# First expert's rows picked out on TensorE from SBUF; weight slabs no longer held for the scatter

### What does this kernel compute?

```python
logits = h @ w_router                       # (288, 8)
top_v, top_i = lax.top_k(logits, 2)
combine = sum(softmax(top_v)[..., None] * one_hot(top_i, 8))
for e in range(8):
    out = out + combine[..., e:e + 1] * swiglu(h, w_up[e], w_down[e])   # hidden width 3584
```

### What does the change do?

Expert 0's rows no longer go through DRAM. DVE makes, for each block of tokens, a one-hot operand `first_pick` of 96 columns: a token's row holds a one in the column of its slot in expert 0. TensorE multiplies the token rows in SBUF by it, eight feature groups by three token blocks (summed in PSUM) by four strips, into PSUM banks 2 and 4, and ACT copies the two banks into `hg[0]`. The wait on line 769 is gone. Experts 1 to 7 still go through the scatter and the table; ACT loads expert 1's rows as soon as the scatter has landed. The reduce of the counts moves ahead of `rank2`, and the wait for the `xrow` copies moves behind the new products.

```diff
@@ -197,6 +197,7 @@
         hraw = view(arena, 3456, KT * CAP)
         htok = view(arena, 6912, 3, D)
         htokv = view(arena, 6912, 3, 4, KT * 32)
+        first_pick = view(arena, 5376, TT, CAP)
         xrow = [xT[:, :, :].rearrange("p k t -> p (k t)")[:, D * b:D * b + D] for b in range(2)]
         xrow.append(view(arena, 5888, D))
         ylo = [eslot[0][:, 0:D], eslot[0][:, D:2 * D], eslot[1][:, 0:D]]
@@ -219,6 +220,7 @@
         slot_row = two(7).bitcast(I32)
         hi_7, hi_at = arena[:, 10284:10287], arena[:, 10287:10290]
         slot_early, slot_late = arena[:, 10290:10293].bitcast(I32), arena[:, 10293:10296].bitcast(I32)
+        lo_0, rank_0 = arena[:, 10302:10305], arena[:, 10305:10308]
         lo_a, lo_b = arena[:, 10296:10299], arena[:, 10299:10302]
         route = arena[:, 9984:10592]
         rcount = arena[0:1, 10764:10768]
@@ -555,7 +557,7 @@
 
 
 
-        LOOP = dict(m_hgT=1, m_slab=21, m_exp=2 * TT, m_gated=2 * TT, m_hid=2 * TT, m_hidT=2 * TT, m_y=2)
+        LOOP = dict(m_slab=21, m_exp=2 * TT, m_gated=2 * TT, m_hid=2 * TT, m_hidT=2 * TT, m_y=2)
         loop_signals = {name: sem(name) for name in LOOP}
         loop_raised = dict.fromkeys(LOOP, 0)
         (w_router_in, rounds_ready, dve_loop, top_apart, top_exp, chosen_ready, router_x, router_sq, token_rstd) = map(
@@ -565,9 +567,11 @@
          pool_step) = map(
             sem, ("x_seeded", "tok_half0", "tok_half1", "slots_ready", "x_scattered", "x_here", "y_out", "y_added",
                   "out_stored", "pool_step"))
+        tok_scaled, picked, gathered, first_here, row_turned = map(
+            sem, ("tok_scaled", "picked", "gathered", "first_here", "row_turned"))
         lo_here = [sem(f"lo_here{b}") for b in range(3)]
         hi_here = [sem(f"hi_here{b}") for b in range(3)]
-        NDVE = 9
+        NDVE = 10
 
         def lat(name, it, k):
 
@@ -765,8 +769,6 @@
                             sp.wait_ge(*eslab_used(it, n - MRING))
                         else:
                             sp.wait_ge(*eslab_used(it - 1, n - MRING + len(eslabs)))
-                        if e == 0 and n == 4:
-                            sp.wait_ge(x_scattered, 96 * (r + 1))
                         if kind == "d":
                             src = down_v[:, e, k0:k0 + nk, :]
                         else:
@@ -927,7 +929,9 @@
             pool.wait_ge(tok_half0, 3)
             for b, (t0, n) in enumerate(BLK):
                 half = htokv[0:n, b, :, 0:P]
-                step(gp.tensor_tensor(half, half, t_rstd[0:n, b:b + 1].unsqueeze(2).to_broadcast([n, 4, P]), ALU.mult))
+                gp.tensor_tensor(half, half, t_rstd[0:n, b:b + 1].unsqueeze(2).to_broadcast([n, 4, P]), ALU.mult
+                                 ).then_inc(tok_scaled, 1)
+            pool.wait_ge(tok_scaled, 3)
             pool.wait_ge(tok_half1, 3)
             pool.wait_ge(x_seeded, 64)
             last_row = pool.alloc_register("last_row")
@@ -1707,15 +1711,26 @@
                 ins = put(acc[0:1, 32:32 + NEXP], ones[0:n, 0:1], chosen[0:n, b, :], False, b == 2)
             close_bank(ins, ("rank", 0))
             turn_rows(2)
-            for b in range(3):
-                for k in range(2):
-                    pe.wait_ge(*drained(("xrow", b, k)))
             pe.wait_ge(*drained(("htok", 2, 1)))
             pe.wait_ge(*drained(("rank", 0)))
             gate_bank, up_bank, y_bank = (0, 1, 2), (3, 4, 5), (6, 7)
+            first_bank = (2, 4)
             end = pe.alloc_register("pe_rounds")
 
             with pe.Fori(0, end) as r:
+                pe.wait_ge(tok_scaled, 3)
+                pe.wait_ge(tok_half1, 3)
+                pe.wait_ge(picked, 3 * r + 3)
+                for k in range(KT):
+                    for b, (t0, n) in enumerate(BLK):
+                        for q in range(4):
+                            ins = put(bank[first_bank[k // 4]][32 * q:32 * q + 32, CAP * (k % 4):CAP * (k % 4) + CAP],
+                                      htokv[0:n, b, q, 32 * k:32 * k + 32], first_pick[0:n, b, :], b == 0, b == 2)
+                    if k % 4 == 3:
+                        ins.then_inc(gathered, 1)
+                for b in range(3):
+                    for k in range(2):
+                        pe.wait_ge(*drained(("xrow", b, k)))
                 for e in range(NEXP):
                     it = expert(r, e)
 
@@ -1748,7 +1763,10 @@
                                               t == 0 and b % 2 == 0, t == 27)
                         ins.then_inc(*lup("m_slab"))
 
-                    pe.wait_ge(*lat("m_hgT", it, 1))
+                    if e == 0:
+                        pe.wait_ge(first_here, 2 * r + 2)
+                    else:
+                        pe.wait_ge(row_turned, 7 * r + e)
                     pe.wait_ge(*lat("m_gated", it - 1, 2 * TT))
                     for n in range(4):
                         slab_product(n, gate_bank)
@@ -2178,9 +2196,13 @@
                     act.dma_start(dst, yb[32 * q:32 * q + 32, :, :]).then_inc(y_out, 16)
 
             with act.Fori(0, end) as r:
+                for i in range(2):
+                    act.wait_ge(gathered, 2 * r + i + 1)
+                    fn(hg[0][:, :, 4 * i:4 * i + 4, :].rearrange("p f k t -> p k f t"),
+                       bank[(2, 4)[i]][:, 0:4 * CAP].rearrange("p (k f t) -> p k f t", k=4, f=TT), ACT.Copy
+                       ).then_inc(first_here, 1)
                 act.wait_ge(x_scattered, 96 * (r + 1))
-                act.wait_ge(*lat("m_hgT", expert(r, 0) - 1, 1))
-                load_rows(0)
+                load_rows(1)
                 for e in range(NEXP):
                     it = expert(r, e)
 
@@ -2191,8 +2213,8 @@
                         for b in range(TT):
                             fn(ex[:, b, :], bank[b][:, 0:f], ACT.Tanh, scale=0.5).then_inc(*lup("m_exp"))
 
-                    if e < NEXP - 1:
-                        act.wait_ge(*lat("m_hgT", it, 1))
+                    if 0 < e < NEXP - 1:
+                        act.wait_ge(row_turned, 7 * r + e)
                         load_rows(e + 1)
                     gate_exp("A")
                     gate_exp("B")
@@ -2824,6 +2846,7 @@
             step(tt(pick, iota[:, 0:NEXP].unsqueeze(1).unsqueeze(1).to_broadcast([P, 3, 2, NEXP]),
                     order2.unsqueeze(3).to_broadcast([P, 3, 2, NEXP]), ALU.is_equal))
             step(ve.tensor_scalar(first_slot, order2, float(CAP), OFF_END - 1, ALU.mult, ALU.add))
+            step(ve.tensor_scalar(lo_0, order2[:, :, 0], 0.0, None, ALU.is_equal))
             step(ve.tensor_scalar(hi_7, order2[:, :, 1], float(NEXP - 1), OFF_END, ALU.is_equal, ALU.mult))
             e1, den, p1, p2 = (rw[:, i, :] for i in range(4))
             step(tt(e1, top[:, :, 1], top[:, :, 0], ALU.subtract))
@@ -2845,14 +2868,23 @@
                 ins.then_inc(slots_ready, 1)
                 dve.wait_ge(slots_ready, done)
 
+            def pick_first(step):
+
+                step(tt(rank_0, rank2[:, :, 0], lo_0, ALU.mult))
+                for b, (t0, n) in enumerate(BLK):
+                    ve.tensor_scalar(first_pick[0:n, b, :].rearrange("p (f t) -> p f t", f=TT),
+                                     iota[0:n, 1:CAP + 1].rearrange("p (t f) -> p f t", f=TT), rank_0[0:n, b:b + 1], None,
+                                     ALU.is_equal).then_inc(picked, 1)
+
             key = ("rank", 0)
             dve.wait_ge(*filled(key))
             step(tt(prod[:, 0:2], psum(key)[:, 0:16].rearrange("p (b e) -> p b e", b=2).unsqueeze(2)
                     .to_broadcast([P, 2, 2, NEXP]), pick[:, 0:2], ALU.mult))
             step(tt(prod[0:TS, 2], psum(key)[0:TS, 16:24].unsqueeze(1).to_broadcast([TS, 2, NEXP]), pick[0:TS, 2], ALU.mult))
+            empty(ve.tensor_reduce(rcount[:, 0:1], psum(key)[0:1, 32:32 + NEXP], AX.X, ALU.max), key)
             step(ve.tensor_reduce(rank2, prod, AX.X, ALU.add))
+            pick_first(step)
             to_slots(step, 1)
-            empty(ve.tensor_reduce(rcount[:, 0:1], psum(key)[0:1, 32:32 + NEXP], AX.X, ALU.max), key)
             step(ve.tensor_scalar(rcount[:, 1:2], rcount[:, 0:1], float(CAP), 1.0, ALU.is_gt, ALU.add))
             step(ve.scalar_tensor_tensor(rcount[:, 2:3], rcount[:, 0:1], 2.0 * CAP, rcount[:, 1:2], ALU.is_gt, ALU.add))
             ins = ve.tensor_copy(rounds, rcount[:, 2:3])
...
@@ -2891,12 +2923,11 @@
                     ins.then_inc(dve_loop, 1)
                     dve.wait_ge(dve_loop, r * NDVE + order[0])
 
-                def turn_expert(it, e):
-
-                    dve.wait_ge(x_here, 64 * (it + 1))
-                    ve.transpose(hg[e % 2].rearrange("p b k t -> p (b k t)"), hraw).then_inc(*lup("m_hgT"))
-
-                turn_expert(expert(r, 0), 0)
+                def turn_expert(e):
+
+                    dve.wait_ge(x_here, 64 * (7 * r + e))
+                    ve.transpose(hg[e % 2].rearrange("p b k t -> p (b k t)"), hraw).then_inc(row_turned, 1)
+
```

(5 more changed lines are left out.)

### What did one profiled run look like?

The page is one execution under the profiler, slowest core; times in us unless marked ns, Lnnn a source line. Parts: engine busy times, 40 slices in busy tenths (PEclk is TensorE's granted clock), DMA queues, the critical chain, the costliest instruction groups (busy, mean ns, idle before and its releaser), DMA issues.

```text
span 2219.0 us, 42955 instructions
## 1 busy us (share of the span) xinstructions
PE 2144.9 (97%) x19266; PEld 1327.1 (60%) x19266; DVE 593.7 (27%) x1150; ACT 371.5 (17%) x666; POOL 107.4 (5%) x156
## 2 busy tenths in 40 slices
PE   7999999999999999999999949999999999999996
PEld 6777777767777777777777732434343434343433
DVE  5394323433110125833244221010101010101012
ACT  3323424311000032334332020000000000000000
POOL 2001120000000000011100010000000000000001
PEclk9999999999999999999999979999999999999998
DMA  5334535584454553354465559999999999999996
GB/s 163 128 115 131 161 111 169 156 250 133 134 139 114 144 154 115 120 163 126 127 185 151 195 217 352 407 406 414 406 414 407 414 407 414 398 413 405 406 411 232
DMA packets 299367, 549.68 MB, mean 248 GB/s; under 512 B 12552, under 2 KB 229770, under 8 KB 282736
## 3 DMA queue, kind: packets, MB, share of 16 engines
q1 hardware_dynamic: 289964, 535.84, 67.5%
q10 hardware_dynamic: 7540, 6.37, 1.0%
q0 software_dynamic: 1680, 4.72, 0.6%
HBM read 528.72 MB, written 22.90 MB: 249 GB/s over the span
## 4 chain that ended last, share of the span: by engine, by line
PE 92%; DMA 3%; DVE 3%; issue 1%; ACT 1%; ACTq 1%; SPq 0%; POOL 0%; DVEq 0%; POOLq 0%
PE bank L979 89%; PE bank L985 2%; DMA mem<-in_w_moe_down_dram 1%; DMA mem<-xslots 1%; ACT mem L1796 0%; DMA mem<-in_cache_kv_w_dram 0%; DVE mem L2537 0%; DVE col L2540 0%; DVE mem L2508 0%; DVE mem L2229 0%; DVE mem L2550 0%; DVE mem L2553 0%; ACTq L2105 0%; DMA hv<-in_ssm_d_dram 0%; POOL xslots L919 0%
## 5 line engine op out<-in xcount | busy, mean ns | idle before, releaser
L979 PE MATMUL bank<-mem 128*32 128x256 f32 (+8 forms) x11744 | 997.7, 406 | 43.7 <-DVE mem L2897 30.2
L979 PEld LDWEIGHTS bank<-mem 128*32 128x32 f32 (+4 forms) x11744 | 557.7, 121 | 465.2 <-issue 264.1
L979 PE MATMUL bank<-hflat,mem 128*128 128x288 f32 (+1 forms) x2896 | 714.1, 407 | 0.0
L979 PEld LDWEIGHTS bank<-hflat,mem 128*128 128x128 f32 (+1 forms) x2896 | 536.0, 189 | 162.0 <-issue 19.3
L1796 ACT ACTIVATE mem<-bank 128x288 f32<-128x288 f32 (+7 forms) x340 | 155.6, 463 | 819.1 <-PE bank L979 789.4
L979 PE MATMUL bank<-mem,steps 128*32 128x384 f32 (+1 forms) x3072 | 289.3, 539 | 0.0
L979 PEld LDWEIGHTS bank<-mem,steps 128*32 128x32 f32 x3072 | 93.4, 110 | 194.4 <-issue 193.6
L2233 DVE SCALAR_TENSOR_TENSOR hflat<-hflat,bank 128x512 f32<-128x512 f32 x24 | 15.1, 683 | 406.1 <-ACT hflat L1796 406.1
L1796 ACT ACTIVATE hflat<-bank 128x512 f32<-128x512 f32 (+1 forms) x40 | 19.6, 553 | 591.8 <-PE bank L979 591.8
L2233 DVE SCALAR_TENSOR_TENSOR mem<-mem,bank 128x288 f32<-128x288 f32 (+1 forms) x93 | 43.2, 479 | 215.8 <-ACT mem L1796 177.9
L1796 ACT ACTIVATE mem<-mem 128x1152 f32<-128x1152 f32 (+8 forms) x102 | 80.2, 786 | 101.0 <-DVE mem L2307 71.3
(11 more groups left out here) (231 smaller groups left out, 721.9 us busy)
## 6 DMA issues: line engine op xcount, KB each, us to landing
mem<-in_w_moe_up_dram SPq DMA_DIRECT2D x64, 2048.0 KB, 18.9
mem<-in_w_moe_down_dram SPq DMA_DIRECT2D x56, 2048.0 KB, 19.9
mem<-in_w_moe_up_dram SPq DMA_DIRECT2D x32, 2304.0 KB, 20.8
mem<-in_w_in_dram SPq DMA_DIRECT2D x70, 1024.0 KB, 5.3
mem<-in_w_moe_up_dram SPq DMA_DIRECT2D x16, 1536.0 KB, 19.6
mem<-in_w_ffn_up_dram SPq DMA_DIRECT2D x44, 512.0 KB, 4.7
mem<-in_cache_kv_w_dram SPq DMA_DIRECT2D x26, 512.0 KB, 6.0
mem<-in_w_ffn_down_dram SPq DMA_DIRECT2D x16, 704.0 KB, 5.4
```

The lines of the kernel that those rows point to most:

```text
L979: return mm(out, lhsT, rhs, start=start, stop=stop, skip_group_check=True)
```

### What were the times without the change?

| | us |
|---|---|
| median of three runs (2220.51, 2222.3, 2229.97) | 2222.3 |
| profiled execution | 2220.84 |
| its span in the profile | 2219.0 |
| TensorE matmuls busy in the span | 2144.9 |
| DVE, ACT, GpSimd busy | 593.7, 371.5, 107.4 |

### What happened to the run time?

Run time went down by 0.71%.

| | before | after |
|---|---|---|
| median of the runs, us | 2222.3 | 2211.51 (5 runs, 2207.43 to 2213.47) |
| profiled execution, us | 2220.84 | 2210.3 |
| its span, us | 2219.0 | 2208.5 |

The ratio of the runs is 0.9929, with a 95% interval of 0.9909 to 0.995. The changed kernel was run twice more beside the kernel before, on two chips: 2211.3 us and 0.9931 [0.9912, 0.9949], 2212.3 us and 0.9957 [0.9943, 0.9971]. Its own median hardly moves; that of the kernel before does (2229.19 and 2224.45 there). By the medians the gain is 11 to 18 us, by the ratios 0.4 to 0.7%.

The account below looks back on a forecast made before the run. Bound by TensorE and the weight-slab DMA stream together. Slab 7 11.2 us earlier, less 0.2 and 0.5 at the end, gave 10.5 us: 2210.3 profiled, 2211.8 as median, range 2206 to 2218.

Parts of the forecast that it names:

- Both limits bind: Whole expert stretch: TensorE's lead over the slab DMAs ends where the program ends; earlier TensorE needs an equally earlier stream.
- Steps 1 and 2: Expert 0's weight stream: slabs issued without the hold, 4.92 us each; the scatter beside them costs 7.4 us.
- rival of the mixed rate: Slab stream before slab 7: all five slabs at 366 GB/s, gain only 6.5 us, about 2215.8; chance 0.13.
- Step 3: Row loads: one remains beside slabs ahead of slab 7, costing 2.2 us; slab 7 lands 11.2 us earlier in sum.
- Step 4: Gather on TensorE ahead of slab 0: 192 passes at 42 ns, 8.1 us plus 1.6; slab 0 17.9 us earlier.
- a slow gather: Gather ahead of slab 0: 56 ns a pass, doubled at half clock, 21.5 us, ending at 2217; chance 0.06.
- one without overlap: TensorE's queue ahead of slab 0: 192 passes at 277 ns, 53 us, about 2249; chance 0.05.
- Step 5: Slab 7's slot: free at 1322, slab 6 landing near 1332, so the queue stays filled with some 6 us to spare.
- Step 6: GpSimd's scatter lasts 17 us instead of 7, free with 30 us of cover; pick_first at the end costs 0.2 us.
- Step 7: The last slabs: more of the result-row gather lies before the last slab, 0 to 1 us lost, 0.5 taken.
- The waits of TensorE: Last three experts: TensorE waits for slabs, 8 us or so in all, its lead spent after some 120 slabs.
- the rival in which TensorE sets the end alone: Whole expert stretch: a fuller queue moves slabs faster, the whole 17.9 us comes, about 2204; chance 0.08.

Follow-up runs that it names:

- the later gather put into the kernel before: Kernel before, with the early gather of result rows waiting for 19 slabs of the last expert instead of 16: 2226.49 us, ratio 1.0003.
- hold put back: Changed kernel with slab 4 of expert 0 again waiting for the scatter, the gather staying on TensorE: 2219.14 us, ratio 0.9963.
- the second execution: The changed kernel itself run again, unaltered, beside the kernel before on another chip: 2211.3 us, ratio 0.9931.
- the third: The changed kernel itself run once more, unaltered, on a third chip beside the kernel before: 2212.3 us, ratio 0.9957.
- the later gather: Changed kernel with the gather of earlier experts' result rows waiting for 19 last-expert slabs instead of 16: 2207.02 us, 0.9911; again 2207.68 us, 0.9932.
- gather twice: Changed kernel with the whole gather on TensorE done twice, 192 passes more ahead of slab 0: 2219.78 us, ratio 0.9963.
- no hold alone: Kernel before with only slab 4's wait for the scatter removed, expert 0's rows still through scatter and table: 2231.63 us, ratio 1.002.

### Why was the prediction right, step by step?

The forecast, 2211.8 us, lies 0.3 us from the median, and the profiled execution has the 2210.3 that the sum gave. Part of that closeness is luck: the sum was 10.5 us, the trace gained 12.1 from slab 2 on and lost 1.5 ahead of it. Inside the 12.1, too, errors cancel: the gain is 11.6 us at slab 9, close to the sum's 11.2; the stream gains 2.7 more up to slab 167, a term that the sum doesn't have, and the end gives back 2.2, where the sum had 0.7.

- **Both limits bind: right, and shown.** An earlier end of the stream alone gains nothing (the later gather put into the kernel before, 1.0003); a much earlier TensorE with the stream held gains 5.9 of its 17.3 us (hold put back); both together gain 12.1.
- **Steps 1 and 2, the stream: right.** From slab 2's landing to slab 6's, four slabs and the scatter took 26.8 us; the steps had 4 x 4.92 + 7.4 = 27.1. The rival of the mixed rate at 366 GB/s is out, with 420 and 424 GB/s beside the scatter. Where 347 to 363 GB/s stand after, the row loads run beside the slabs, as at the 366 of the earlier trace rows.
- **Step 3, the row load: right in size, wrong in place.** It was put ahead of slab 7; the slow scatter held it back to 1332.5, and it fell on slabs 8 and 9, where the gain shrinks from 13.8 us (slab 7) to 11.6 (slab 9). The sum had 11.2 for slab 7.
- **Step 4, the gather: right.** Predicted 8.1 + 1.6 us with slab 0 17.9 us earlier. The 1.6 us for the clock was the author's estimate, half of the 3.1 us at 0.50 in the earlier trace rows, and no run shows it as a term; of the three executions of the changed kernel one had nearly the whole gather slow and two had none of it so. In the profiled execution nearly all 192 passes ran at half the clock (0.50 to 0.52), 9.9 us or 52 ns each; slab 0 came 17.3 us earlier. In the second execution they took 6.4 us, in the third 6.2, 32 to 33 ns each. So 42 ns a pass was no pass's price, but lay between the two. The rivals of a slow gather or one without overlap are out: although one pass lasts 353 ns in the trace (mean of the form), 192 of them took 9.9 us. (Slab 0 in the slow gather's rival comes out at 1326.8 by its own terms, not 1327.5; nothing hangs on it.)
- **Step 5, slab 7's slot: the cover was mis-sized.** Predicted 6 us, measured 3.1 to 4.7. The term that was left out is that a slab issued into an empty queue took 9.0 us to land (7.4 in one run), not one slab's 4.9. This stood in the earlier trace rows (8.9 us for slab 7 before); it decided nothing here, but the run with a doubled gather lost 7 us at slab 7 by it where the expectation had far less.
- **Step 6, the scatter: too short, without effect.** 17 us predicted, 23.8 measured. The pace of the row loads' packets was no measure for it; the cover of 30 us shrank to 24 and held. The tail's 0.2 us did not show: DVE's last operation ends at 2207.8, 0.8 us later behind the last store's issue than before, as forecast, but the store lands at 2205.24 + 2.8 = 2208.0, behind it. The store took 0.4 us longer than before, which no run explains.
- **Step 7, the end: the sign right, the size too small.** 0.5 us predicted. The step read the burst off the last slab alone, 6.7 us behind the one before it; but that one had landed 9.6 us behind slab 165. Measured by the 5.08 us between the slabs ahead of them, the burst made the last slabs 6.1 us late before (16.21 us for two instead of 10.16) and 6.9 after (22.19 for three instead of 15.24). Before, most of this was free, as TensorE was still busy. After, the later gather gives back 6.2 us against the profiled execution and 4.1 to 4.7 against the two others and 4.6 in the medians; 1.7 of the 6.2 are matmuls at half the clock behind TensorE's last wait (12.30 us for two slabs in the chain, with the clock at 0.50 from 2181 to 2184; 10.6 in the two other executions, with 1.00 throughout). They do not show as a loss in the sum since the stream had gained more than predicted by then, 14.3 us at slab 167.
- **The waits of TensorE: right in kind, too many.** 8 us in the last three experts were forecast, from a start at +19.4 and a lead spent after 120 slabs. The profiled execution shows 3.9, at the end alone; the two other executions 6.1 and 8.0, from about slab 130 and slab 110 on, and the 8.0 belong to a start at +16.2. Start and waits add up: 20.0 + 3.9, 18.3 + 6.1 and 16.2 + 8.0 are 23.9, 24.4 and 24.2; by them a start at +19.4 goes with some 5 us. What TensorE gains at the start it gives back in waits, one to one, so the rival in which TensorE sets the end alone is out for the changed kernel. With the later result gather it is the case.

Landing times grew as forecast, and sooner than before: for expert 1's slabs the median is 15.8 us (before 12.8), for expert 5's 25.2 (before 23.0). SP's line 778, its issues from 1426 to 1530 us (slabs 27 to 46) and from 2053 to 2156 (slabs 148 to 167):

```profile
DMA to landing us min/median/max: 14.1/16.3/18.2
...
DMA to landing us min/median/max: 24.5/29.3/30.5
```

What stays open: from slab 9 to slab 167 the stream took 837.7 us before, 838.1 with the gather twice and 838.4 with no hold alone, and 834.9 to 835.8 in the six with slab 0 started by +23.1 and the early burst. It is a third of a per cent, but 2.7 of the 12.1 us; that fuller queues move slabs a little faster would fit, and no run isolates it.

### What carries over to other kernels?

Where an engine's lead over its feed ends just where the program ends, each limit has to be moved by as much as the other; one edit alone then shows half the gain, as the gather with the hold put back (0.9963), or nothing, as the later result gather in the kernel before (1.0003), or even a loss, as the hold taken out alone (1.002). Find the first transfer that needs a freed buffer and write down two times for it, when the stream could bring it and when its issue plus the latency of an empty queue would (7.4 to 9.0 us here); the later one moves everything behind it. After a gain, look again at what had been hidden at the end: the burst of result rows beside the last slabs was almost free before and cost 4 to 6 us after, and moving it took one number.

### What was not expected of the hardware?

**The clock at the same place differs from one execution to the next.** In the profiled execution TensorE was idle from 1304.18 to 1306.39; the clock fell from 1.00 to 0.50 at about 1306.8, in the gather, and came back only at 1320.5 with TensorE busy in nearly all of that time. In the second execution of the same kernel it fell ahead of that, in windows that show TensorE busy throughout, and the gather had the full clock (windows, second execution; the clock is the third number from the end):

```profile
1298.00:1300.00 2.00, 2.00 (x10) 1.26 (x11) 1.72 (x12) 1.34 (x3) 0.00 (x0) 0.50 0.79 262
...
1304.00:1306.00 2.00, 2.00 (x19) 1.70 (x20) 0.65 (x5) 0.20 (x1) 0.00 (x0) 0.50 1.01 426
...
1308.00:1310.00 2.00, 2.00 (x67) 1.38 (x65) 1.64 (x11) 1.53 (x3) 0.42 (x1) 1.00 1.03 426
```

Nearly all 192 passes of the gather were slow in one execution, 9.9 us in all, and none in the two others, 6.4 and 6.2 us. A single profile is no price for such a stretch.

**The scatter pays for a full stream by waiting, the stream hardly pays for it.** Beside slabs the scatter took 23.8 us instead of 9.5, while the slabs and the scatter together kept 420 to 424 GB/s. Expert 1's first row loads landed 8 to 12 us after their issue beside slabs (profiled execution after); row loads into a queue that had run dry took 2.7 us (no hold alone, gather twice). Not all small transfers are so cheap for the stream: the row loads held it at 347 to 363 GB/s, and the burst of result rows made the last three slabs 6.9 us late.
